# Expert blocks of 128 rows: a third part of 32 rows behind a branch of its own

## The chip, the cores and the metric

One Trainium2 chip, one of its cores. The metric is the device time of one execution in microseconds (us). PE is the tensor engine's array and PEld its weight loads, DVE is VectorE, ACT is ScalarE, POOL is GpSimd, SP is SyncE, which here issues most of the DMA.

## The reference

Two layers of a decoder in float32 over 1024 tokens of 1024 values. Layer 0 mixes with latent attention and gated DeltaNet heads, layer 1 with chunkwise retention. Each layer ends in a mixture of experts: a group of 8 out of 32 experts is picked per token, then the best two experts in it, so 2048 pairs of token and expert have to be worked on per layer.

```python
def expert_block(args):
    xs, e = args
    hid = jax.nn.silu(xs @ w_gate[e]) * (xs @ w_up[e])
    return hid @ w_down[e]
```

`w_gate[e]` and `w_up[e]` are 1024 x 512, `w_down[e]` is 512 x 1024, all float32: 2.097 MB each. The results, weighted by the router, are added up per token, and a residual and a layer norm follow. How many rows an expert gets depends on the data.

## The kernel before

The program is a row of stages with a barrier of all engines between them. For each of the two layers there are a routing stage (`route`), an expert stage (`experts`) and a stage that adds the rows up (`combine`). The tags f0 and f1 in the names of tiles are the two layers: f0r, f0e, f0w, f0k, f0c and so on.

**Blocks.** The 32 experts are worked on in their order, one block each, in places 2 to 33 of a list with `NBLK` places. A block holds up to `CAP` = 96 rows: a low part of 64 (`LOW`) and a second part of 32 (`REST`). An expert with more than 96 rows gets a further block at the list's end, in place 34 and on, with the rest of its rows. `route` works out the rows of each place on VectorE, PE and POOL and leaves the tables `token` (which rows of x to gather, `SETS` = 3 sets of 32), `dest` (where results go), `full` (one flag per place: more than 64 rows) and `expert`.

**Packing.** PE's columns are split in four groups of 32. `gate_up_low` (L3131) multiplies the two sets of 32 rows with all of gate and up: 64 calls, 128 pairs of a weight load and a matmul in the trace, since a float32 call makes two pairs. `gate_up_rest` (L3140) does the second part, 64 pairs. `down_low` (L3148) has 16 pairs and `down_rest` (L3156) 32. The last two carry the hidden rows of the block before.

**Branches.** Only PE branches. After the low gates it loads the flag `full` of the place into a register; if the flag is set it runs `gate_up_rest`, and otherwise it only counts the semaphore up. The same after `down_low`. ACT, DVE, POOL and SP run the second part's instructions for every block, on whatever stands in its tiles (the accumulators are cleared once, L3301).

**Order of the work.** PE for block p: low gates of p, second gates of p, then down of block p-1. The first four blocks are written out; a loop on the device takes three blocks a pass (one for each of `UNIT` = 3 buffers, u = 0, 1, 2) for places 6 to 32; a further loop of one block a pass takes place 33 and what overflows. In the first block of a pass PE loads the flag of the block before again as well. ACT per block: scale and shift the next block's turned rows (L3222, eight instructions), then Silu of the low part (L3229) and of the second (L3234). DVE per block: turn the next block's rows (L3261), gate times up for both parts (L3267, L3270), turn the hidden rows (L3276, L3280), scale the results of the block before (L3288, two instructions). POOL: gather the rows of the block three places on (L2670, one indirect DMA for each set), scatter the results (L3085, one for each part). PE waits before each low gates for the weights, the scaled rows and both hidden products of the block before.

**Weights.** SP asks for gate (L2929), up (L2930) and down (L2933) of a block as soon as PE has marked the block three places earlier as done, in program order on one queue. Buffer u = 1 of gate and up is called f0k or f1k, the others f0w or f1w. The first two experts' weights are asked for during routing; the next loads wait until the first block's gather has landed. After the last weights SP asks for the residual rows that `combine` needs (L2913).

## Time and profile before

| | |
|---|---|
| median of 3 runs | 3129.79 us (3127.59 to 3137.13) |
| the profiled execution's own time | 3121.79 us |
| its span in the profile | 3120.1 us, 55626 instructions |
| busy over the span | PE 90%, PEld 52%, DVE 45%, ACT 30%, POOL 25% |
| DMA over the span | 636.50 MB, mean 204 GB/s |

The profile shows one execution; its clock starts at the span's start. Busy shares are means over stages with quite different limits, so what bounds a stage is read from that stage alone. In an order of time a row gives start, duration, engine, line, operation, output and inputs, and how many alike are merged; in square brackets stands how long the engine was idle before it and what ended that. "issue" is time in which the engine waited for nothing that the profile shows. Matmuls overlap and their ends are modelled, so starts are the safer numbers. The expert stages run from 940 to 1470 us (layer 0) and from 2515 to 3061 us (layer 1).

### The profile page before, as it was taken

What the parts mean: (1) busy time and instruction counts of PE and PEld (TensorE: products, weight loads), DVE (VectorE), ACT (ScalarE), POOL (GpSimd) and SP (SyncE); (2) the same over time, 40 slices, a digit from 0 to 9 for tenths busy, and PEclk for the clock granted to TensorE, in tenths of its full rate; (3) what the DMA queues carried; (4) which work ended last, traced back from release to release, by engine and by line L of the source; (5) the groups of instructions that cost most, each with busy time, mean ns of one, the idle gap of its engine ahead of it and who ended that gap; (6) DMA issues with size and microseconds to landing.
All of it is one profiled execution on the core that took longest, in us unless ns stands there. A gap on an engine that the chain in (4) does not pass through costs nothing. (4 is left out here: it accounts for less than half of the span.)

```text
span 3120.1 us, 55626 instructions
## 1 busy us (share of the span) xinstructions
PE 2814.9 (90%) x21473; PEld 1617.3 (52%) x21474; DVE 1410.8 (45%) x3111; ACT 935.8 (30%) x1971; POOL 779.7 (25%) x1184
## 2 busy tenths in 40 slices
PE   8979999689998998988899999999799999887775
PEld 6546644377444554544466666666444455444332
DVE  4467878575562222222744444444333432322225
ACT  2134433134122222221444444444311122212212
POOL 1000010174002334232433333332100023423333
PEclk9989999799999999989999999999899999999988
DMA  8400046233239999997611011111241199999986
GB/s 310 138 14 1 1 158 200 79 98 92 90 151 370 420 421 421 422 420 318 217 51 53 29 36 53 54 53 39 94 178 35 64 389 413 405 422 420 421 369 242
DMA packets 182145, 636.50 MB, mean 204 GB/s; under 512 B 53528, under 2 KB 112783, under 8 KB 155735
## 3 DMA queue, kind: packets, MB, share of 16 engines
q1 hardware_dynamic: 151958, 584.31, 48.3%
q0 software_dynamic: 20304, 42.04, 3.5%
q10 hardware_dynamic: 9712, 7.87, 0.8%
q8 instruction: 108, 1.77, 0.2%
q14 instruction: 63, 0.51, 0.1%
HBM read 599.04 MB, written 53.40 MB: 209 GB/s over the span
## 5 line engine op out<-in xcount | busy, mean ns | idle before, releaser
L3131 PE MATMUL f1e_pgu<-f1w_gu,f1e_xT 128*32 128x256 f32 x2944 | 187.1, 406 | 71.9 <-DMA f1w_gu<-in_moe_w_up_dram 67.1
L3131 PE MATMUL f0e_pgu<-f0w_gu,f0e_xT 128*32 128x256 f32 x2816 | 178.8, 405 | 40.3 <-DMA f0w_gu<-in_moe_w_up_dram 29.0
L3131 PEld LDWEIGHTS f1e_pgu<-f1w_gu,f1e_xT 128*32 128x32 f32 x2944 | 112.4, 117 | 151.8 <-issue 96.2
L3222 ACT ACTIVATE f1e_xT<-f1e_xT,ffn_mod 128x96 f32<-128x96 f32 x272 | 101.1, 454 | 286.8 <-DVE f1e_xT L3261 286.8
L3222 ACT ACTIVATE f0e_xT<-f0e_xT,ffn_mod 128x96 f32<-128x96 f32 x264 | 98.1, 454 | 284.2 <-DVE f0e_xT L3261 284.2
L2321 PE MATMUL ret_pa<-ret_w,hT_mix 128*128 128x384 f32 x512 | 177.5, 490 | 1.9 <-PEq L3322 1.9
L543 PE MATMUL gc_pq<-hT_mix,gc_w 128*128 128x512 f32 x384 | 170.3, 603 | 0.7 <-PEq L948 0.7
L3131 PEld LDWEIGHTS f0e_pgu<-f0w_gu,f0e_xT 128*32 128x32 f32 x2816 | 107.9, 117 | 113.1 <-issue 68.4
L2309 POOL TENSOR_TENSOR ret_z<-ret_z,ret_gain 128x256 f32<-128x256 f32 x64 | 46.4, 725 | 459.3 <-DVE ret_z L2620 459.3
L3148 PE MATMUL f1e_pd<-f1w_d,f1e_hidT 128*64 128x512 f32 x528 | 125.0, 616 | 16.2 <-DVE f1e_hidT L3280 6.6
L3148 PE MATMUL f0e_pd<-f0w_d,f0e_hidT 128*64 128x512 f32 x512 | 116.9, 598 | 7.7 <-issue 3.7
L2321 PEld LDWEIGHTS ret_pa<-ret_w,hT_mix 128*128 128x128 f32 x512 | 93.3, 192 | 54.9 <-issue 3.6
L543 PEld LDWEIGHTS gc_pq<-hT_mix,gc_w 128*128 128x128 f32 x384 | 73.5, 193 | 90.8 <-issue 90.8
L2670 POOL DMA_INDIRECT f_xg<-x,f1e_idx x93 | 95.5, 1027 | 47.0 <-issue 26.8
L3267 DVE TENSOR_TENSOR f1e_hid<-f1e_hs,f1e_pgu 128x256 f32<-128x256 f32 x33 | 13.9, 421 | 202.5 <-ACT f1e_hs L3229 202.5
L2670 POOL DMA_INDIRECT f_xg<-x,f0e_idx x90 | 92.4, 1027 | 45.5 <-issue 27.1
L2560 DVE TENSOR_TENSOR ret_proj<-ret_two,mo_first 128x384 f32<-128x384 f32 x64 | 35.4, 554 | 142.1 <-PE mo_first L2321 141.3
L3261 DVE STREAM_TRANSPOSE f1e_xT<-f_xg 128x768 f32<-128x768 f32 x34 | 53.9, 1586 | 91.7 <-DMA f_xg<-x,f1e_idx 81.5
L505 POOL MEMSET gc_eps<- 128x1 f32 x1 | 0.1, 99 | 380.9 <-POOLq L948 380.9
L3267 DVE TENSOR_TENSOR f0e_hid<-f0e_hs,f0e_pgu 128x256 f32<-128x256 f32 x32 | 13.5, 421 | 173.5 <-ACT f0e_hs L3229 151.0
L2321 PE MATMUL ret_pb<-ret_wsum,ret_hsum 128*128 128x384 f32 x256 | 87.9, 487 | 1.2 <-issue 1.2
L3261 DVE STREAM_TRANSPOSE f0e_xT<-f_xg 128x768 f32<-128x768 f32 x33 | 52.7, 1597 | 78.4 <-DMA f_xg<-x,f0e_idx 65.1
(682 smaller groups left out, 5831.7 us busy)
## 6 DMA issues: line engine op xcount, KB each, us to landing
f1w_d<-in_moe_w_down_dram SPq DMA_DIRECT2D x33, 2048.0 KB
f0w_d<-in_moe_w_down_dram SPq DMA_DIRECT2D x32, 2048.0 KB
f1w_gu<-in_moe_w_gate_dram SPq DMA_DIRECT2D x23, 2048.0 KB
f1w_gu<-in_moe_w_up_dram SPq DMA_DIRECT2D x23, 2048.0 KB
f0w_gu<-in_moe_w_gate_dram SPq DMA_DIRECT2D x22, 2048.0 KB
f0w_gu<-in_moe_w_up_dram SPq DMA_DIRECT2D x22, 2048.0 KB
gc_land<-in_ada_w_dram SPq DMA_DIRECT2D x48, 512.0 KB, 5.1
f0k_gu<-in_moe_w_gate_dram SPq DMA_DIRECT2D x10, 2048.0 KB
```

Of the source, the lines that this page charges most:

```text
L505: pool.memset(eps[:, :], RMS_EPS)
L543: mm = pe.matmul(pq[u][:, half * 512:(half + 1) * 512], w[u][:, kk, :], g.hT[:, kk, half * 512:(half + 1) * 512], start=(kk == 0), stop=(k ...
L2309: pool.tensor_tensor(zb, zb, gain[:, h, :], ALU.mult).then_inc(S["gained"], 1)
L2321: mm = pe.matmul(bank[:, 0:HW], tokens[:, kk, :], weights[:, kk, :], start=(kk == 0 and not add), stop=(kk == KH - 1), skip_group_check=True)
L2560: dve.tensor_tensor(out, a, b, ALU.add).then_inc(S[done], 1)
L2670: pool.indirect_dma_start(out=self.xg[u][:, j, :], out_offset=None, in_=quarters, in_offset=bass.IndirectOffsetOnAxis(ap=places(j), axis=0 ...
L3131: mm = pe.matmul(pgu[0][q * REST:(q + 1) * REST, n * 2 * FQ:(n + 1) * 2 * FQ], xT[u][:, kk, n * REST:(n + 1) * REST], ew.gu[u][:, :, kk, q ...
L3148: mm = pe.matmul(pd[0][h * LOW:(h + 1) * LOW, :], hidT[0][:, k, :], ew.d[u][:, k, h * DH:(h + 1) * DH], start=(k == 0), stop=(k == KF - 1) ...
L3222: ins = act.activation(xT[u][:, kk, :], xT[u][:, kk, :], ACT.Identity, bias=shift[:, kk:kk + 1], scale=scale[:, kk:kk + 1])
L3261: dve.transpose(xT[u][:, :, :].rearrange("p b (j s) -> p j b s", j=SETS), xg[u][:, :, :].rearrange("p j (i b) -> p j b i", b=KD)).then_inc ...
L3267: dve.tensor_tensor(hid[0][:, :, :], hs[0][:, :, :], low_gu[:, :, FQ:2 * FQ], ALU.mult).then_inc(S["hid_a"], 1)
```

## The change

A block now holds up to 128 rows: the low part of 64 and two parts of 32, each behind a branch of its own. The table `full` has two flags per place, `dest` has three sets and `token` four. Every engine has a third part beside the second: PE a branch after the second gates and one after the second part of down, with 64 and 32 pairs behind them; ACT a third Silu, DVE a third product, a third turn of hidden rows, a third scaling; POOL a fourth gather and a third scatter for each block. The turn (L3261), the scaling and shifting (L3222) and the tiles `xg` and `xT` grow from 96 to 128 rows. SP, PE, ACT, DVE and POOL wait for the third part's semaphores beside the second's. `NBLK` falls from 57 to 51. Two more accumulators are cleared.

```diff
-SETS = 3
-CAP = LOW + REST
+SETS = 4
+CAP = LOW + 2 * REST
...
-        self.dest = g.sb(ctx, f"{tag}_dest", [P, 2, NBLK], I32)
+        self.dest = g.sb(ctx, f"{tag}_dest", [P, 3, NBLK], I32)
...
-        self.full = g.sb(ctx, f"{tag}_full", [1, NBLK], I32)
+        self.full = g.sb(ctx, f"{tag}_full", [1, 2, NBLK], I32)
...
-            for c in range(4):
-                mm = pe.matmul(pl[c * REST:(c + 1) * REST, NBLK:2 * NBLK], g.ident[:, LOW:CAP], pairf[:, :], start=True,
-                               stop=True, skip_group_check=True)
+            for i in range(2):
+                for c in range(4):
+                    mm = pe.matmul(pl[c * REST:(c + 1) * REST, (i + 1) * NBLK:(i + 2) * NBLK],
+                                   g.ident[:, LOW + i * REST:LOW + (i + 1) * REST], pairf[:, :], start=True,
+                                   stop=True, skip_group_check=True)
...
-            ts(r.full[:, :], pk[LOW:LOW + 1, 0:NBLK], 0.5, None, ALU.is_gt)
+            for i in range(2):
+                ts(r.full[:, i, :], pk[LOW + i * REST:LOW + i * REST + 1, 0:NBLK], 0.5, None, ALU.is_gt)
...
                 sp.wait_ge(S["gu_b"], nth(m, u) - UNIT)
+                sp.wait_ge(S["gu_c"], nth(m, u) - UNIT)
                 ew.load_gu(sp, u, e)
...
-                for s, (rows, parts) in enumerate(((halves, 2), (quarters, 4))):
+                for s, (rows, parts) in enumerate(((halves, 2), (quarters, 4), (quarters, 4))):
...
                 pool.wait_ge(S["yb"], nth(m, u))
+                pool.wait_ge(S["yc"], nth(m, u))
...
                 down_low(u).then_inc(S["down_a"], 1)
-                with pe.If(second > 0):
-                    down_rest(u).then_inc(S["down_b"], 1)
-                with pe.Else():
-                    pe.sem_inc(S["down_b"], 1)
+                for i, done in ((1, "down_b"), (2, "down_c")):
+                    with pe.If(second[i - 1] > 0):
+                        down_rest(u, i).then_inc(S[done], 1)
+                    with pe.Else():
+                        pe.sem_inc(S[done], 1)
 
             def is_full(m, u):
-                return pe.value_load(full[0:1, bass.ds(m, 1), u], min_val=0, max_val=1)
+                return [pe.value_load(full[0:1, i, bass.ds(m, 1), u], min_val=0, max_val=1) for i in range(2)]
...
                 reach(pe, S["hid_b"], n - 1)
+                reach(pe, S["hid_c"], n - 1)
                 gate_up_low(u).then_inc(S["gu_a"], 1)
 
             def rest_gates(u, second):
-                with pe.If(second > 0):
-                    gate_up_rest(u).then_inc(S["gu_b"], 1)
-                with pe.Else():
-                    pe.sem_inc(S["gu_b"], 1)
+                for i, done in ((1, "gu_b"), (2, "gu_c")):
+                    with pe.If(second[i - 1] > 0):
+                        gate_up_rest(u, i).then_inc(S[done], 1)
+                    with pe.Else():
+                        pe.sem_inc(S[done], 1)
...
+                act.wait_ge(S["gu_c"], n)
                 if u == 0:
                     act.sem_inc(S["gu_free"], 1)
-                reach(act, S["hid_b"], n - 1)
-                act.activation(hs[1][:, :], pgu[1][:, 0:FQ], ACT.Silu).then_inc(S["silu_b"], 1)
+                reach(act, S["hid_c"], n - 1)
+                act.activation(hs[2][:, :], pgu[2][:, 0:FQ], ACT.Silu).then_inc(S["silu_c"], 1)
...
+                dve.wait_ge(S["silu_c"], n)
+                reach(dve, S["hT_c"], n - 1)
+                dve.tensor_tensor(hid[2][:, :], hs[2][:, :], pgu[2][:, FQ:2 * FQ], ALU.mult).then_inc(S["hid_c"], 1)
...
+                reach(dve, S["down_c"], n - 1)
+                dve.wait_ge(S["hid_c"], n)
+                dve.transpose(hidT[2][:, :, :], hid[2][:, :].rearrange("p (i k) -> p k i", k=KF)).then_inc(S["hT_c"], 1)
...
-                for s, (down, done, width) in enumerate((("down_a", "ya", DH), ("down_b", "yb", DQ))):
+                for s, (down, done, width) in enumerate((("down_a", "ya", DH), ("down_b", "yb", DQ), ("down_c", "yc", DQ))):
...
-            for bank in (pgu[1], pd[1]):
+            for bank in (pgu[1], pd[1], pgu[2], pd[2]):
```

## Rows read from the trace of the kernel before

**Rows 1.** Layer 0: length, busy us (PE, PEld, DVE, ACT, POOL), PE's clock, DMA share, GB/s.

```profile
985.00:1440.00 455.00, 414.19 (x5523) 218.94 (x5517) 118.84 (x202) 100.61 (x285) 153.53 (x198) 0.96 1.01 421
```

**Rows 2.** DMA queues from 1060 to 1440 us, complete: packets, MB, share of time.

```profile
q1 hardware_dynamic: 10227, 147.77, 92.5%
q0 software_dynamic: 6384, 12.23, 8.4%
q14 instruction: 2, 0.02, 0.0%
```

**Rows 3.** PE in order of time, layer 0.

```profile
996.67 7.09 PE L3131 MATMUL f0e_pgu<-f0w_gu,f0e_xT 128*32 128x256 f32 x128
1003.58 5.01 PE L3140 MATMUL f0e_pgu<-f0w_gu,f0e_xT 128*32 128x256 f32 x64
1008.52 3.65 PE L3148 MATMUL f0e_pd<-f0w_d,f0e_hidT 128*64 128x512 f32 x16
1012.11 1.93 PE L3156 MATMUL f0e_pd<-f0w_d,f0e_hidT 128*32 128x256 f32 x32
1013.86 7.11 PE L3131 MATMUL f0e_pgu<-f0w_gu,f0e_xT 128*32 128x256 f32 x128
1022.05 3.65 PE L3148 MATMUL f0e_pd<-f0w_d,f0e_hidT 128*64 128x512 f32 x16 [1.08 <-issue]
...
1040.13 7.12 PE L3131 MATMUL f0e_pgu<-f0w_gu,f0e_xT 128*32 128x256 f32 x126 [1.50 <-issue]
...
1214.01 7.64 PE L3131 MATMUL f0e_pgu<-f0k_gu,f0e_xT 128*32 128x256 f32 x128
1221.58 3.65 PE L3148 MATMUL f0e_pd<-f0w_d,f0e_hidT 128*64 128x512 f32 x16
1225.16 7.55 PE L3131 MATMUL f0e_pgu<-f0w_gu,f0e_xT 128*32 128x256 f32 x128
```

**Rows 4.** GB/s in 40 equal slices: first 2520 to 2725 us, then 940 to 1060.

```profile
GB/s 404 415 417 415 425 432 227 396 418 428 417 433 408 424 418 416 313 412 425 420 414 428 408 428 420 425 220 393 431 413 438 417 411 423 412 431 413 428 403 417
...
GB/s 52 251 429 414 408 417 393 421 434 431 421 410 76 137 399 395 418 417 423 421 421 415 432 425 406 421 411 429 422 408 428 406 423 418 417 418 428 397 418 432
```

**Rows 5.** SP in order of time, layer 0: first and last row of 27 asked pieces.

```profile
979.63 0.33 SPq L2933 DMA_DIRECT2D f0w_d<-in_moe_w_down_dram  x1
...
1108.16 17.64 SPq L2933 DMA_DIRECT2D f0w_d<-in_moe_w_down_dram  x2
```

**Rows 6.** The gates' tile, layer 1 and layer 0: count, duration in ns, first and last start.

```profile
L3229 ACT ACTIVATE f1e_hs<-f1e_pgu x33: 357/383/385, 2533.8 to 3049.2; 128x256 f32<-128x256 f32 x33
...
L3229 ACT ACTIVATE f0e_hs<-f0e_pgu x32: 357/383/386, 961.7 to 1454.5; 128x256 f32<-128x256 f32 x32
```

**Rows 7.** DVE in order of time, layer 1: scaling of the last two blocks.

```profile
3034.75 1.02 DVE L3288 TENSOR_TENSOR f1e_y<-f1e_pd,f_gate 128x512 f32<-128x512 f32 x2 [4.21 <-PE f1e_pd L3148]
...
3055.16 1.02 DVE L3288 TENSOR_TENSOR f1e_y<-f1e_pd,f_gate 128x512 f32<-128x512 f32 x2 [2.50 <-PE f1e_pd L3148]
```

**Rows 8.** Order of time, start of layer 0's expert stage: the third gather, the first turn.

```profile
939.62 1.00 POOL L2670 DMA_INDIRECT f_xg<-x,f_token  x1 [0.30 <-DVEq L2686]
...
942.53 1.56 DVE L3261 STREAM_TRANSPOSE f0e_xT<-f_xg 128x768 f32<-128x768 f32 x1 [1.66 <-DMA f_xg<-x,f_token]
```

**Rows 9.** Order of time, layer 0's last block: the second part's steps.

```profile
1457.23 0.28 ACT L3234 ACTIVATE f0e_hs<-f0e_pgu 128x128 f32<-128x128 f32 x1 [2.36 <-PE f0e_pgu L3140]
1457.54 0.29 DVE L3270 TENSOR_TENSOR f0e_hid<-f0e_hs,f0e_pgu 128x128 f32<-128x128 f32 x1 [2.12 <-ACT f0e_hs L3234]
...
1458.29 0.36 DVE L3280 STREAM_TRANSPOSE f0e_hidT<-f0e_hid 128x128 f32<-128x128 f32 x1
...
1464.57 0.42 DVE L3288 TENSOR_TENSOR f0e_y<-f0e_pd,f_gate 128x256 f32<-128x256 f32 x1 [1.25 <-PE f0e_pd L3156]
...
1467.62 0.99 POOL L3085 DMA_INDIRECT expert_rows<-f0e_y,f0e_didx  x1 [0.30 <-issue]
```

**Rows 10.** DMA queues from 940 to 1060 us: the instruction queue.

```profile
q8 instruction: 13, 0.21, 0.7%
```

More of the change, by code:

```diff
@@ L240, in _ @@
             ch.mark(pool.tensor_scalar(g.quarter[:, :], g.tok[:, 0, 0:1], REST + 0.5, None, ALU.is_gt))
-            ch.do(pool.tensor_scalar(last[:, :], g.tok[:, 0, 0:1], CAP + 0.5, None, ALU.is_gt))
+            ch.do(pool.tensor_scalar(last[:, :], g.tok[:, 0, 0:1], LOW + REST + 0.5, None, ALU.is_gt))
             ch.do(pool.tensor_tensor(g.quarter[:, :], g.quarter[:, :], g.low_half[:, :], ALU.add))
@@ L2898, in _ @@
             ts(r.dest[:, 0, :], pl[:, 0:NBLK], 2.0, g.low_half[:, 0:1], ALU.mult, ALU.add)
-            ts(r.dest[:, 1, :], pl[:, NBLK:2 * NBLK], 4.0, g.quarter[:, 0:1], ALU.mult, ALU.add)
+            ts(r.dest[:, 1:3, :].rearrange("p s n -> p (s n)"), pl[:, NBLK:3 * NBLK], 4.0, g.quarter[:, 0:1], ALU.mult, ALU.add)
 class ResidualRows:
@@ L2957, in experts @@
         idx = [sb(f"idx{u}", [P, SETS], I32) for u in range(UNIT)]
-        didx = [sb(f"didx{u}", [P, 2], I32) for u in range(UNIT)]
+        didx = [sb(f"didx{u}", [P, 3], I32) for u in range(UNIT)]
         xg = r.xg
         xT = [sb(f"xT{u}", [P, KD, CAP]) for u in range(UNIT)]
-        hs = [sb("hs0", [P, 2, FQ]), sb("hs1", [P, FQ])]
-        hid = [sb("hid0", [P, 2, FQ]), sb("hid1", [P, FQ])]
-        hidT = [sb("hidT0", [P, KF, LOW]), sb("hidT1", [P, KF, REST])]
-        y = [[sb(f"y{u}_0", [P, DH]), sb(f"y{u}_1", [P, DQ])] for u in range(UNIT)]
-        pgu = [g.ps(ctx, f"{tag}_pgu{s}", [P, 512]) for s in range(2)]
-        pd = [g.ps(ctx, f"{tag}_pd{s}", [P, 512]) for s in range(2)]
+        hs = [sb("hs0", [P, 2, FQ]), sb("hs1", [P, FQ]), sb("hs2", [P, FQ])]
+        hid = [sb("hid0", [P, 2, FQ]), sb("hid1", [P, FQ]), sb("hid2", [P, FQ])]
+        hidT = [sb("hidT0", [P, KF, LOW]), sb("hidT1", [P, KF, REST]), sb("hidT2", [P, KF, REST])]
+        y = [[sb(f"y{u}_0", [P, DH]), sb(f"y{u}_1", [P, DQ]), sb(f"y{u}_2", [P, DQ])] for u in range(UNIT)]
+        pgu = [g.ps(ctx, f"{tag}_pgu{s}", [P, 512]) for s in range(3)]
+        pd = [g.ps(ctx, f"{tag}_pd{s}", [P, 512]) for s in range(3)]
         low_gu = pgu[0][:, :].rearrange("p (n c) -> p n c", n=2)
-        names = "xt xa gu_a gu_b silu_a silu_b hid_a hid_b hT_a hT_b down_a down_b ya yb asked left cleared gu_free d_free".split()
+        names = "xt xa gu_a gu_b gu_c silu_a silu_b silu_c hid_a hid_b hid_c hT_a hT_b hT_c down_a down_b down_c ya yb yc asked left cleared gu_free d_free".split()
         S = dict(zip(names, g.sems(ctx, tag, *names)))
@@ L3015, in experts @@
         expert = r.expert[:, :].rearrange("a (m u) -> a m u", u=UNIT)
-        full = r.full[:, :].rearrange("a (m u) -> a m u", u=UNIT)
+        full = r.full[:, :, :].rearrange("a i (m u) -> a i m u", u=UNIT)
         @block.sync
@@ L3049, in _ @@
             sp.wait_ge(S["gu_b"], nth(LAST_UNIT, KEPT))
+            sp.wait_ge(S["gu_c"], nth(LAST_UNIT, KEPT))
             kept.load(sp)
@@ L3201, in _ @@
             g.keep_warm(pe, pgu[0][:, :], 4)
-            pe.wait_ge(S["cleared"], 2)
+            pe.wait_ge(S["cleared"], 4)
             prior = None
@@ L3212, in _ @@
                 low_gates(0, tail_held(p), tail_nth(p))
-                second = pe.value_load(r.full[0:1, bass.ds(p, 1)], min_val=0, max_val=1)
+                second = [pe.value_load(r.full[0:1, i, bass.ds(p, 1)], min_val=0, max_val=1) for i in range(2)]
                 rest_gates(0, second)
@@ L3230, in silus @@
                 act.wait_ge(S["gu_b"], n)
+                reach(act, S["hid_b"], n - 1)
+                act.activation(hs[1][:, :], pgu[1][:, 0:FQ], ACT.Silu).then_inc(S["silu_b"], 1)
+                act.wait_ge(S["gu_c"], n)
                 if u == 0:
                     act.sem_inc(S["gu_free"], 1)
-                reach(act, S["hid_b"], n - 1)
-                act.activation(hs[1][:, :], pgu[1][:, 0:FQ], ACT.Silu).then_inc(S["silu_b"], 1)
+                reach(act, S["hid_c"], n - 1)
+                act.activation(hs[2][:, :], pgu[2][:, 0:FQ], ACT.Silu).then_inc(S["silu_c"], 1)
             def block_of(m, u):
@@ L3260, in turn @@
                 reach(dve, S["gu_b"], free)
+                reach(dve, S["gu_c"], free)
                 dve.transpose(xT[u][:, :, :].rearrange("p b (j s) -> p j b s", j=SETS),
@@ L3280, in hidden_turn @@
                 dve.transpose(hidT[1][:, :, :], hid[1][:, :].rearrange("p (i k) -> p k i", k=KF)).then_inc(S["hT_b"], 1)
+                reach(dve, S["down_c"], n - 1)
+                dve.wait_ge(S["hid_c"], n)
+                dve.transpose(hidT[2][:, :, :], hid[2][:, :].rearrange("p (i k) -> p k i", k=KF)).then_inc(S["hT_c"], 1)
             def gate_rows(u, used, n):
-                reach(dve, slots["stored"][u], (used - 1) * 32)
-                for s, (down, done, width) in enumerate((("down_a", "ya", DH), ("down_b", "yb", DQ))):
+                reach(dve, slots["stored"][u], (used - 1) * 48)
+                for s, (down, done, width) in enumerate((("down_a", "ya", DH), ("down_b", "yb", DQ), ("down_c", "yc", DQ))):
                     dve.wait_ge(S[down], n)
-                    if s and u == 0:
+                    if s == 2 and u == 0:
                         dve.sem_inc(S["d_free"], 1)
```

17 lines of the change are left out of this document (11 added, 6 removed).

## The prediction

> **What bounds the kernel now.** I read the stages first, then the transfer queues, then the tensor engine's order of time. The change touches the two expert stages alone. There the transfers run at their limit: in 455 us of layer 0 the DMA share is 1.01 at 421 GB/s, while PE is busy 91% [rows 1]. The weights' queue carries 147.77 MB in 380 us, 388.9 GB/s [rows 2], so an expert's three pieces of 2.097 MB cost 16.2 us. Against this stands PE: a block with over 64 rows holds it 17.2 us (996.67 to 1013.86), one without some 11.2 (1214.01 to 1225.16) [rows 3]. So runs of full blocks are bound by PE, other runs by the weights, and three buffers lie between.
>
> Where that cushion is empty decides the case. In layer 1 the rate, otherwise above 390 GB/s, falls to 227, 313 and 220 in slices of 5.1 us (the last ends at 2658); in layer 0 it falls to 76 and 137 at 976 to 982 us [rows 4] and not again. From there SP asks for 27 pieces until the second of the pair that ends the row at 1108.16 (1108.16 + 17.64 = 1125.8) [rows 5]; 27 x 2.097 MB at 388.9 GB/s take 145.6 us, and 979.6 + 145.6 = 1125.2. So until 1126 us in layer 0 (11 blocks begin there) and 2658 us in layer 1 (8 blocks) I take each us by which PE is later to be a us lost: the transfers pause, and nothing behind gives it back.
>
> Layer 0 runs 32 blocks and layer 1 runs 33, counted by Silu [rows 6]. The reference's router, evaluated on its inputs, gives 17 experts over 64 rows in layer 0, none over 96, and 10 over 64 in layer 1 with one over 96: expert 6, with 100. So exactly one block goes, and the third part runs once, in the seventh block of layer 1.
>
> **The change, part by part.** *Removed:* the last block. From the scaling of the block before it to its own, 3034.75 to 3055.16, are 20.4 us [rows 7]; what follows a last block (scatter, barrier) stays. The 6.3 MB that it loads and the residual rows queued behind them move ahead under work already there. **-20.4**
>
> *Third part of expert 6.* It lies in the stretch without cushion. A full block's gates take 996.67 to 1008.52 = 11.9 us, an empty one's 1214.01 to 1221.58 = 7.6, the second 32 rows of down 1012.11 to 1013.86 = 1.75 [rows 3]: 4.3 + 1.8. **+6.1**
>
> *Branches on PE, per block.* Added: one more register load (two in the first block of a loop pass), a branch after the gates and one after down. The trace has no second branch in a row, so I bound it. Below: after down, a branch not taken costs nothing (1221.58 to 1225.16 is 3.58 us for 16 matmuls, no gap), since PE's slow matmuls hide the sequencer; so 0.2 with a load. Above: gates without the branch are 6.91 us (996.67 to 1003.58), with one not taken 7.57, so 0.65; with a further load (1013.86 to 1022.05) 8.19, 0.6 more; 1.6 with room for the branch after down [rows 3]. I take 0.75, near the branch not taken after gates, the row most like it. It counts 11 times in layer 0's start, 8 times in layer 1's, 4 times behind layer 0's last wait for weights and once in layer 1's last block; in between the cushion hides it, and if it were gone each block there would pay too. 24 x 0.75. **+18.0**
>
> A rule speaks for less. The Trainium skill, Advanced Engine Details and Errata, Control Flow Timing, gives about 108 ns to a compare-and-branch and 51 ns to a plain one. By it a block would pay, as an estimate, 0.3 us and the sum would come out 10.8 us lower. The trace does not agree for the one branch that it shows after the gates, 0.65 us.
>
> *Start of each stage.* The fourth gather: POOL 1.3 us (1.00 and the 0.30 ahead of it), and SP's second loads and the turn of the first block wait for it. The turn grows from 768 to 1024 columns: 1.56 x 1/3 = 0.5 [rows 8]. ScalarE's eight instructions grow by 32 columns: 0.6 by a quarter of a Silu's 0.28 each, taken as 0.2, since part of each is fixed. The next block waits for the hidden rows, now also the third: Silu 0.28 and product 0.29 [rows 9]. 2.6 for each stage; 1.3 if landings hide the rest; 3.9 if the second block's own fourth gather counts too. **+5.2**
>
> *End of each stage.* Behind the last block, in series: third product 0.29, transpose 0.36, scaling 0.42, scatter 1.3 [rows 9]. 2.4 each; 1.3 if only the scatter shows. **+4.8**
>
> *Costed at nothing.* POOL issues one gather and one scatter more per block and waits for one more result; behind it stands the next gather, for which the turn on VectorE waits. Its cover is its idle time: 153.53 busy of 455 us [rows 1] are 5.5 of a block's 16.2, and 2.6 more leave half free; without it the sum would grow by what is left of 2.6 per block. VectorE (118.84) and ScalarE (100.61) [rows 1] take four and one small instructions more per block. SP waits for the third part's mark before each load, and behind that all later loads stand; the lateness is PE's, counted above. Empty sets point out of bounds, so bytes stay. Routing gains a few small products and loses columns (57 to 51), within 0.5 us either way. Two more memsets run while the first rows land.
>
> *Sum:* -20.4 + 6.1 + 18.0 + 5.2 + 4.8 = **+13.7 us**. Against the profiled execution, 3121.79 us around a span of 3120.1, that is 3135.5; its time lies 8.0 us under the median of the three runs, 3129.79, and the forecast is made on that median: **3143.5**. With branches at 0.2 and 1.6 the sum is 0.5 and 34.1: 3130 to 3164.
>
> **Rivals.**
> *Hidden branches: not slower.* Place: PE's sequencer after the gates. If it runs ahead of the array there as it does after down, branches cost 0, and the sum is -4.3: 3125.5; with starts and ends at their lower bounds, -9.1: 3120.7. It decides once a block pays under 0.18 us (24 x 0.18 = 4.3). For it: the branch after down. Against it: 0.65 us after the gates, where the queue is emptiest.
>
> *The loop is fetched anew.* PE's loop of three blocks holds 3 x 480 = 1440 loads and matmuls (256 + 128 in the gates, 32 + 64 in down); it becomes 3 x 672 = 2016. The instruction queue q8 carries 13 packets, 0.21 MB, between 940 and 1060 us [rows 10] and is not in the list from 1060 to 1440 [rows 2]: 1440 stay resident. Whether 2016 and their waits do, no row shows. If not, each pass fetches while the weights fill the engines. Price: the one gap of a first pass, 1.50 us at 1040.13 [rows 3]. At the 3 turns of the loop in the stretches without cushion, and at every second of the 24 blocks (two blocks of layer 0's first pass skip a part, one shows the gap): 4.5 + 18.0 on top, +36.2: 3166. The Trainium skill, Runtime: NRT & Kernel Launch, Instruction fetch mechanics, says PE's instruction memory holds 2048 instructions, filled in 16 KiB blocks. By that rule the loop with its waits would not stay; the packets' size (0.21 MB in 13) and the resident loop agree with it, no run here shows the limit.
>
> That the change doesn't do what it says would need an expert over 128 rows, or none over 96; the counts exclude both.
>
> **How the numbers follow.** Forecast 0.50, hidden branches 0.30, fetched loop 0.20. A measurement of this kernel can tell about 0.3%, 9.4 us. Faster needs hidden branches and also less at starts and ends than their bounds: 0.12. Within: the rest of that rival, 0.18, and the forecast's low end (a branch under some 0.55), 0.12: 0.30. Slower: 0.58. The range runs from the first rival's lower bound, a little extended, to the second's time: 3118 to 3167; the forecast's own is 3130 to 3164.
>
> **What would show it.** Right: 32 Silu groups in each layer, one run of third-part matmuls near 2625 to 2640 us; layer 1's last scaling some 20 us earlier against its first gates, less what the early blocks lose; empty gates 8.2 to 8.5 us instead of 7.6; longer dips of the transfer rate around 2555 to 2660, and new ones in layer 0 near 1028 and 1126; the first gates 2 us later after the routing. Wrong: empty gates still at 7.6 us (first rival); instruction packets through the whole of both stages and gaps at the first block of each pass (second); early blocks later without a dip in the rate, so that the cushion was there; or a POOL that no longer waits for results.

## The result, and the profile after

The changed kernel takes 3449.26 us (median of 4 runs, 3435.59 to 3449.89) against 3128.69 of the kernel before in the same comparison: a ratio of 1.1003 [1.0981, 1.1024], 320 us slower. The forecast was 3143.5 us with a range up to 3167. Its direction holds, its size is off by a factor of some 23, and the direction is luck: the terms that made the forecast slower than before are not the ones that made the kernel slower.

The page of the changed kernel, its lines of span, busy time, tensor engine, transfer rate (40 slices of 86 us) and instruction queue:

```profile
span 3447.6 us, 56884 instructions
...
PE 2919.7 (85%) x21457; PEld 1632.4 (47%) x21458; DVE 1495.7 (43%) x3302; ACT 965.9 (28%) x2025; POOL 905.3 (26%) x1307
...
PE   8989998789987776777899999999899887676665
...
GB/s 291 116 13 1 68 188 131 80 102 76 161 323 313 295 342 319 310 344 226 247 45 49 49 49 49 46 41 44 202 37 34 336 350 314 299 348 310 323 310 164
...
q8 instruction: 281, 4.60, 0.6%
```

In both expert stages the rate lies at 295 to 350 GB/s, and PE is less busy there too: the stages are bound neither by the weights nor by matmuls. Layer 0, columns as in [rows 1], and the transfer queues from 1060 to 1440 us as in [rows 2]:

```profile
985.00:1440.00 455.00, 348.31 (x4192) 165.82 (x4188) 115.49 (x211) 85.01 (x232) 157.05 (x189) 0.90 0.80 321
```

```profile
q1 hardware_dynamic: 7745, 112.74, 72.7%
q0 software_dynamic: 6624, 9.42, 7.0%
q8 instruction: 58, 0.95, 1.1%
q14 instruction: 2, 0.02, 0.0%
```

321 GB/s stand where 421 stood [rows 1], and the instruction queue q8, absent there before [rows 2], brings 58 packets of 16 kB. PE in order of time, over one turn of its loop, answers to [rows 3]:

```profile
1056.73 8.45 PE L3139 MATMUL f0e_pgu<-f0k_gu,f0e_xT 128*32 128x256 f32 x128
1072.65 6.16 PE L3157 MATMUL f0e_pd<-f0w_d,f0e_hidT 128*64 128x512 f32 x16 [7.46 <-issue]
...
1102.95 8.98 PE L3139 MATMUL f0e_pgu<-f0w_gu,f0e_xT 128*32 128x256 f32 x103 [5.01 <-issue]
...
1124.57 8.52 PE L3139 MATMUL f0e_pgu<-f0k_gu,f0e_xT 128*32 128x256 f32 x128
1134.10 4.17 PE L3148 MATMUL f0e_pgu<-f0k_gu,f0e_xT 128*32 128x256 f32 x51 [1.01 <-issue]
1138.61 1.08 PE L3148 MATMUL f0e_pgu<-f0k_gu,f0e_xT 128*32 128x256 f32 x13 [0.33 <-issue]
1140.59 3.65 PE L3157 MATMUL f0e_pd<-f0w_d,f0e_hidT 128*64 128x512 f32 x16 [0.91 <-issue]
...
1172.56 6.98 PE L3139 MATMUL f0e_pgu<-f0w_gu,f0e_xT 128*32 128x256 f32 x87 [6.06 <-issue]
```

Two things are new. At the first gates of a pass (1102.95, 1172.56) and behind the gates of an empty block (1072.65) PE stands 5 to 7.5 us with "issue" as its releaser: nothing that the profile shows keeps it. And a full block's gates take 16.0 us (1124.57 to 1140.59) instead of 11.9, at an unchanged 380 ns for one of their matmuls. The groups of PE by line show how much of it there is:

```profile
L3139 PE MATMUL f0e_pgu<-f0w_gu,f0e_xT 128*32 128x256 f32 x2816 | 195.5, 414 | 64.5 <-issue 54.4 <-DVE f0e_hid L3291 4.9 <-ACT f0e_xT L3236 3.1
L3139 PE MATMUL f1e_pgu<-f1w_gu,f1e_xT 128*32 128x256 f32 x2816 | 191.7, 411 | 73.7 <-issue 66.8 <-DVE f1e_hid L3291 3.4 <-ACT f1e_xT L3236 1.3
L3157 PE MATMUL f1e_pd<-f1w_d,f1e_hidT 128*64 128x512 f32 x512 | 150.4, 740 | 102.7 <-issue 91.6 <-DVE f1e_hidT L3304 7.5 <-DVE f1e_y L3312 3.5
L3157 PE MATMUL f0e_pd<-f0w_d,f0e_hidT 128*64 128x512 f32 x512 | 143.4, 711 | 74.5 <-issue 69.5 <-DVE f0e_y L3312 2.6 <-DVE f0e_hidT L3301 2.3
```

These four hold 282 us of "issue". The same four groups before, and the page's line of busy time:

```profile
L3131 PE MATMUL f1e_pgu<-f1w_gu,f1e_xT 128*32 128x256 f32 x2944 | 187.1, 406 | 71.9 <-DMA f1w_gu<-in_moe_w_up_dram 67.1 <-DVE f1e_hid L3270 3.1 <-ACT f1e_xT L3222 1.1
L3131 PE MATMUL f0e_pgu<-f0w_gu,f0e_xT 128*32 128x256 f32 x2816 | 178.8, 405 | 40.3 <-DMA f0w_gu<-in_moe_w_up_dram 29.0 <-DVE f0e_hid L3270 5.7 <-ACT f0e_xT L3222 3.9
L3148 PE MATMUL f1e_pd<-f1w_d,f1e_hidT 128*64 128x512 f32 x528 | 125.0, 616 | 16.2 <-DVE f1e_hidT L3280 6.6 <-issue 5.7 <-DVE f1e_y L3288 3.8
L3148 PE MATMUL f0e_pd<-f0w_d,f0e_hidT 128*64 128x512 f32 x512 | 116.9, 598 | 7.7 <-issue 3.7 <-DVE f0e_y L3288 2.0 <-DVE f0e_hidT L3276 1.8
...
PE 2814.9 (90%) x21473; PEld 1617.3 (52%) x21474; DVE 1410.8 (45%) x3111; ACT 935.8 (30%) x1971; POOL 779.7 (25%) x1184
```

They had 9.4 us of "issue", and 96.1 us of waits for the gates' and up projections' weights; those waits are gone, because the weights now come early.

A gap costs more than its own length. Behind the 7.46 us at 1072.65 the 16 matmuls of down take 6.1 us instead of 3.65, and the granted clock of that stretch is 0.58, near the lower of its two levels (0.5 is 1.2 GHz, 1.0 is 2.4 GHz); from 1119.20 to 1122.80, with no gap ahead, it is 1.00 (columns as in [rows 1]):

```profile
1072.60:1078.70 6.10, 6.05 (x16) 1.79 (x16) 0.00 (x0) 0.00 (x0) 0.00 (x0) 0.58 1.02 414
1119.20:1122.80 3.60, 3.60 (x20) 1.06 (x16) 0.48 (x2) 0.45 (x2) 0.00 (x0) 1.00 0.00 0
```

Over the whole run PE is busy 104.8 us longer (2919.7 against 2814.9) for as many matmuls, 73.2 us of it in the four groups above, which begin behind the gaps.

What the change was to do, it does. The Silu groups on the gates' tile of layer 1 and the scalings of its last two blocks, to [rows 6, 7]:

```profile
L3251 ACT ACTIVATE f1e_hs<-f1e_pgu x32: 262/278/283, 2725.8 to 3373.0; 128x128 f32<-128x128 f32 x32
```

```profile
3359.46 1.35 DVE L3312 TENSOR_TENSOR f1e_y<-f1e_pd,f_gate 128x512 f32<-128x512 f32 x3 [5.77 <-PE f1e_pd L3157]
3380.57 1.35 DVE L3312 TENSOR_TENSOR f1e_y<-f1e_pd,f_gate 128x512 f32<-128x512 f32 x3 [3.63 <-PE f1e_pd L3157]
```

Layer 1 has 32 blocks, not 33. From the first gates to the last down matmul, layer 0 takes 688.1 us (517.1 before) and layer 1 675.5 (532.2); that is 314 of the 327.5 us between the two spans.

### The profile page after: what moved, and what is told of

The parts are those of the page before. It is cut to its first block and busy times, and to the rows that moved or that the text cites. A ratio compares the mean times of both kernels' runs of the same rounds, so it can differ in the third digit from the quotient of the medians.

```text
span 3447.6 us, 56884 instructions
## 1 busy us (share of the span) xinstructions
PE 2919.7 (85%) x21457; PEld 1632.4 (47%) x21458; DVE 1495.7 (43%) x3302; ACT 965.9 (28%) x2025; POOL 905.3 (26%) x1307
## 5 line engine op out<-in xcount | busy, mean ns | idle before, releaser
L3157 PE MATMUL f1e_pd<-f1w_d,f1e_hidT 128*64 128x512 f32 x512 | 150.4, 740 | 102.7 <-issue 91.6
L3236 ACT ACTIVATE f1e_xT<-f1e_xT,ffn_mod 128x128 f32<-128x128 f32 x264 | 105.2, 481 | 396.9 <-DVE f1e_xT L3279 369.9
L3236 ACT ACTIVATE f0e_xT<-f0e_xT,ffn_mod 128x128 f32<-128x128 f32 x264 | 105.2, 480 | 363.8 <-DVE f0e_xT L3279 363.8
L3157 PE MATMUL f0e_pd<-f0w_d,f0e_hidT 128*64 128x512 f32 x512 | 143.4, 711 | 74.5 <-issue 69.5
L3157 PEld LDWEIGHTS f1e_pd<-f1w_d,f1e_hidT 128*64 128x64 f32 x512 | 52.7, 167 | 187.6 <-issue 187.6
L2670 POOL DMA_INDIRECT f_xg<-x,f1e_idx x120 | 122.7, 1022 | 56.2 <-issue 33.3
L2670 POOL DMA_INDIRECT f_xg<-x,f0e_idx x120 | 122.6, 1022 | 56.3 <-issue 35.1
L3157 PEld LDWEIGHTS f0e_pd<-f0w_d,f0e_hidT 128*64 128x64 f32 x512 | 45.1, 161 | 159.9 <-issue 159.9
L3091 POOL DMA_INDIRECT expert_rows<-f1e_y,f1e_didx x96 | 96.2, 1002 | 49.3 <-POOL f1e_didx L3100 27.3
L3091 POOL DMA_INDIRECT expert_rows<-f0e_y,f0e_didx x96 | 95.9, 999 | 49.3 <-POOL f0e_didx L3100 27.3
```

What stands on the lines that cost most here:

```text
L2670: pool.indirect_dma_start(out=self.xg[u][:, j, :], out_offset=None, in_=quarters, in_offset=bass.IndirectOffsetOnAxis(ap=places(j), axis=0 ...
L3091: pool.indirect_dma_start(out=rows, out_offset=bass.IndirectOffsetOnAxis(ap=didx[u][:, s:s + 1], axis=0), in_=y[u][s][:, :], in_offset=Non ...
L3157: mm = pe.matmul(pd[0][h * LOW:(h + 1) * LOW, :], hidT[0][:, k, :], ew.d[u][:, k, h * DH:(h + 1) * DH], start=(k == 0), stop=(k == KF - 1) ...
L3236: ins = act.activation(xT[u][:, kk, :], xT[u][:, kk, :], ACT.Identity, bias=shift[:, kk:kk + 1], scale=scale[:, kk:kk + 1])
```

## The experiments

**First round: is it the branch, the skipped code, or the loop's length?** In the compiled program PE's loop over three blocks holds 1,499 instructions before and 2,118 after. Dead branches, never taken, lengthen the loop of the kernel before and do nothing else; the runs differ only in how many matmul calls (four instructions each) stand in them:

```diff
+                with pe.If(second > 1):
+                    for c in range(28):
+                        pe.matmul(pgu[1][c % 4 * REST:(c % 4 + 1) * REST, 0:2 * FQ], xT[u][:, c // 4, LOW:CAP],
...
-                return pe.value_load(full[0:1, bass.ds(m, 1), u], min_val=0, max_val=1)
+                return pe.value_load(full[0:1, bass.ds(m, 1), u], min_val=0, max_val=2)
```

> The kernel before, with a branch that is never taken behind each of the two of a block on TensorE (after the gates, after the down part), each with one matmul call in it; the loop over three blocks grows from 1,499 to 1,535 TensorE instructions, nothing else changes. Theory F (the loop over three blocks has become longer than what TensorE keeps of its code, so that every pass fetches it anew): 3,129 to 3,150 us, and the queue of instructions (q8) quiet from 1060 to 1440 us as before. Theory B (the branches themselves cost the 320 us): 3,400 us or more already here. Theory J (a jump over a long body that isn't executed costs, however long the loop is): 3,129 to 3,150 us, as F.

Measured: 3125.97 us, 0.9992 [0.9977, 1.0007]. The branches cost nothing that can be measured; B falls.

> As the run before, but with 28 matmul calls in the dead branch of the gates and 16 in that of the down part: the loop has 2,039 TensorE instructions, and the bodies jumped over are nearly as long as in the changed kernel. F: within 20 us of the run with small dead bodies, if 2,048 is where it starts; if blocks of 256 have to lie whole, the 9 that 2,039 may touch could already be one too many, and then as the next run. J: 3,350 us or more, in step with the length of the bodies. B: as the run with small dead bodies.

Measured: 3294.94 us, 1.052 [1.0496, 1.0544].

> As the two before, with 32 and 16 calls in the dead branches: 2,087 TensorE instructions in the loop, no third part computed, no fourth gather and no third scatter. F: 3,350 us or more, with 150 or more packets on q8 beyond those of before, spread over both expert stages, 5 us or more before the first gates of each pass. J: a tenth more loss than with 2,039. B: as the run with small dead bodies. If neither this nor any dead branch costs much, the loss lies in the third part's own work on the other engines or in its transfers.

Measured: 3352.93 us, 1.0709 [1.0685, 1.0734]; q8, on the page of this run, brings 180 packets more than the 108 of before:

```profile
q8 instruction: 288, 4.72, 0.6%
```

So 224 us are lost with no third part in the kernel, by code that never runs. F holds, with its start below 2,048. J had put 2,039 higher; what rules it out are the two runs with 1,691 below.

The stub keeps everything of the change but the length of the third bodies:

```diff
-                for kk in range(KD):
-                    for q in range(4):
+                for kk in range(KD if i == 1 else 1):
+                    for q in range(4 if i == 1 else 1):
```

> The changed kernel with one matmul call in place of 32 and of 16 in the third part (it leaves out the third part of the product for expert 6 of layer 1, so 4 rows of one expert); the branches, the fourth gather, the third scatter, the third instructions of ScalarE, VectorE and GpSimd all stay, the loop has 1,566 TensorE instructions. F and J: 3,110 to 3,160 us, where my forecast of 3,143 lay. B, or a loss by the other engines' third parts and by the transfers: 3,350 us or more.

Measured: 3203.72 us, 1.0244 [1.0225, 1.0263], between all that was expected. With q8 as quiet as before (109 packets), 75 us are still lost: a second cause, and not one of code length.

**Second round: what the stub loses, and where the edge lies.** In the stub PE loads two flags a block where it loaded one. One load of their sum replaces them:

```diff
-                return [pe.value_load(full[0:1, i, bass.ds(m, 1), u], min_val=0, max_val=1) for i in range(2)]
+                return pe.value_load(full[0:1, 2, bass.ds(m, 1), u], min_val=0, max_val=2)
```

> The stub of before (it leaves out the third part of the product for expert 6 of layer 1) with one flag in place of two: VectorE adds the two flags once, TensorE loads the sum (0, 1 or 2) with one load where it loaded two, and branches on it being over 0 and over 1. Theory L (the loss of the stub, 75 us, is TensorE standing for the second load of a flag between gates and down part, 2 to 3.5 us a block): 3,110 to 3,135 us, and empty gates back at 8 us. Theory O (the loss is the waits for the third parts of the other engines, or the fourth gather and third scatter): 3,190 us or more, as the stub.

Measured: 3207.14 us, 1.0236 [1.0209, 1.0264]. L falls. The other way round, the kernel before with the small dead branches, which get a load of their own of the same flag:

> The kernel before with small dead branches, whose register now has a load of its own (the same flag loaded twice a block, four times in the first block of a pass); no third part on any engine. L: 3,180 to 3,210 us, gaps of 2 to 3.5 us between gates and down part. O: 3,126 to 3,140 us, as with one load.

Measured: 3140.15 us, 1.0018 [0.9996, 1.004]: as O, so a load is cheap. An empty block's gates in this run, 8.49 us (1136.49 to 1144.98) where 7.6 stood [rows 3]:

```profile
1136.49 7.72 PE L3131 MATMUL f0e_pgu<-f0k_gu,f0e_xT 128*32 128x256 f32 x128
1144.98 3.65 PE L3148 MATMUL f0e_pd<-f0w_d,f0e_hidT 128*64 128x512 f32 x16 [0.78 <-issue]
```

So PE does pay for the load and the branches, and the kernel hardly does. Two lengths between:

> Dead branches with 14 and 12 calls, 1,823 TensorE instructions in the loop. If the code that stays is eight blocks of 256 and a loop may touch one more than fits, 1,823 touches eight or nine: 3,126 to 3,140 us if it still stays, q8 as before; if the loss starts with any growth, a value in proportion between 3,126 (1,535) and 3,295 us (2,039), near 3,220.

Measured: 3233.96 us, 1.0351 [1.0301, 1.04].

> Dead branches with 18 and 16 calls, 1,919 TensorE instructions in the loop. With a sharp edge between 1,919 and 2,039: 3,126 to 3,140 us. With an edge below: 3,230 us or more, and q8 as in the run with 2,039.

Measured: 3261.34 us, 1.0418 [1.039, 1.0446]. The edge is below 1,823, and past it the loss of the whole kernel grows with the length.

**Third round: GpSimd, and the other arms of the branches.** What the stub still has over the run with small dead branches is work on other engines:

```diff
-        for j in range(SETS):
+        for j in range(SETS - 1):
...
-                for s, (rows, parts) in enumerate(((halves, 2), (quarters, 4), (quarters, 4))):
+                for s, (rows, parts) in enumerate(((halves, 2), (quarters, 4))):
```

> The stub with one flag, without the fourth gather and the third scatter (it leaves out the whole third part for expert 6 of layer 1); the third instructions of ScalarE and VectorE, the branches with their other arms and the 128-column tiles stay. Theory G (GpSimd's two added indirect transfers a block slow the feeding of TensorE, 72 us): 3,105 to 3,135 us, full gates back at 12 us from 15. Theory E (the other arms of the two branches, each with a semaphore's increase and a jump) and theory O (the third parts of ScalarE and VectorE, the wider tiles): 3,190 us or more, as with them.

Measured: 3122.38 us, 0.9972 [0.9956, 0.9987]. The whole second loss is gone.

```diff
-        for j in range(SETS):
-            pool.indirect_dma_start(out=self.xg[u][:, j, :], out_offset=None, in_=quarters,
+        for j in range(SETS + 2):
+            pool.indirect_dma_start(out=self.xg[u][:, j, :] if j < SETS else self.xs[u][:, j - SETS, :],
...
```

> The kernel before with two more gathers a block, of the third quarter's rows once more, into a tile that nothing reads; TensorE's code as it was (1,499). G: 3,180 to 3,210 us and full gates of 15 us, although no transfer is waited for any longer and TensorE has nothing new to do. E and O: 3,125 to 3,140 us.

Measured: 3199.61 us, 1.0235 [1.0202, 1.0269]. PE in order of time, layer 0, a full block of this run:

```profile
1092.24 7.66 PE L3133 MATMUL f0e_pgu<-f0k_gu,f0e_xT 128*32 128x256 f32 x128
1099.67 4.30 PE L3142 MATMUL f0e_pgu<-f0k_gu,f0e_xT 128*32 128x256 f32 x40
1104.31 0.64 PE L3142 MATMUL f0e_pgu<-f0k_gu,f0e_xT 128*32 128x256 f32 x5 [0.33 <-issue]
1105.73 1.50 PE L3142 MATMUL f0e_pgu<-f0k_gu,f0e_xT 128*32 128x256 f32 x19 [0.78 <-issue]
1107.16 3.65 PE L3150 MATMUL f0e_pd<-f0w_d,f0e_hidT 128*64 128x512 f32 x16
```

With PE's code untouched, a full block's gates take 14.9 us (1092.24 to 1107.16) instead of 11.9, in short bursts with "issue" between them, as in the changed kernel. The medians of the full blocks are 14.7 and 14.5 in the two layers (12.0 and 11.9 before); 17 blocks at 2.7 us and 10 at 2.6 make 72 us, about the 66 us lost. G is shown from both sides.

One thing in the expectation is not so: VectorE's turn and the next gather now wait for five landed gathers, not three. From 985 to 1440 us the turn waits 100.7 us for them (65.1 before), and PE waits 19.0 us (0.6 before) for the product that VectorE makes behind the turn. So a part of the loss may be this ordinary wait.

The third theory, E, gives the small dead branches another arm each:

```diff
+                with pe.Else():
+                    pe.sem_inc(S["gu_c"], 1)
```

> The kernel before with the small dead branches, each with another arm that raises a semaphore that nothing waits for, as in the changed kernel; 1,547 TensorE instructions. E: 3,190 us or more. G and O: 3,125 to 3,140 us.

Measured: 3131.89 us, 0.9994 [0.9981, 1.0006]. E falls.

> Dead branches with 8 and 7 calls, 1,691 TensorE instructions in the loop, to place the edge between 1,551, where q8 is quiet, and 1,823, where it isn't. If seven blocks of 256 stay (1,792 less what a loop's start is off a block): 3,125 to 3,140 us, q8 quiet. If fewer: near 3,200 us.

Measured: 3184.38 us, 1.0161 [1.014, 1.0183], all of it in one layer. Stretches inside the two loops, columns as in [rows 1]; layer 0 keeps its 420 GB/s, layer 1 does not (417 before in the same stretch):

```profile
1060.00:1440.00 380.00, 342.68 (x4606) 183.24 (x4606) 99.63 (x168) 85.31 (x240) 128.61 (x164) 0.96 1.01 420
2640.00:2940.00 300.00, 223.71 (x2764) 115.85 (x2761) 66.53 (x116) 60.45 (x170) 91.31 (x116) 0.90 0.94 382
```

The transfer queues from 2640 to 2940 us name q8; from 1060 to 1440 they don't:

```profile
q8 instruction: 51, 0.84, 1.3%
```

**Fourth round: place or size, transfer or its making, and what before pays.** The two layers run the same loop at two places of the program, so I moved it:

```diff
             g.keep_warm(pe, pgu[0][:, :], 4)
+            for c in range(18):
+                pe.matmul(pgu[0][:, 0:1], g.ident[:, :], g.ident[:, 0:1], start=True, stop=True, skip_group_check=True)
```

> The dead branches of 8 and 7 calls again (1,691 in the loop), with 18 one-column matmuls ahead of TensorE's part of each expert stage, so that every loop starts 72 and 144 instructions later. Counted in the program, the loop of layer 0 started 43 instructions behind a multiple of 256 and touched seven blocks of 256, that of layer 1 202 behind and touched eight; now it is 115 (eight) and 90 (seven). Theory S (seven blocks stay, a loop that touches eight is fetched anew each pass): the loss changes its layer, q8 runs between 1060 and 1440 us and is quiet in layer 1's loop, the time stays at 3,170 to 3,200 us. Rival (the size alone, or layer 1's own conditions): layer 0 stays quiet, layer 1 goes on losing, the same time.

Measured: 3125.51 us, 1.0003 [0.9988, 1.0018]; q8 is in neither loop:

```profile
1060.00:1440.00 380.00, 341.34 (x4526) 183.58 (x4519) 98.29 (x168) 84.94 (x240) 127.73 (x165) 0.96 1.01 420
2640.00:2940.00 300.00, 242.74 (x3120) 126.92 (x3112) 78.63 (x138) 66.63 (x190) 104.57 (x133) 0.91 1.00 417
```

Half a hit. The loss left layer 1, so the loop's place decides beside its size, and the rival falls. J falls with it: the same bodies, jumped over as often, cost nothing in three of the four loops of these two runs. The loss did not come to layer 0, so the limit is not exactly seven blocks as I count them. All loops together (lengths and starts counted in the program; us from a layer's first gates to its last down matmul in the trace):

```
kernel             loop  start behind a      end, counted       us, layer 0 and 1
                         multiple of 256     from there
before             1499    73,  232          1572, 1731         517  532
dead, small        1535   115,  114          1650, 1649         513  536
dead, 1,691        1691    43,  202          1734, 1893         519  585
the same, moved    1691   115,   90          1806, 1781         512  535
dead, 1,823        1823   199,  198          2022, 2021         576  584
dead, 1,919        1919    55,   54          1974, 1973         575  611
dead, 2,039        2039   215,   22          2254, 2061         604  621
dead, 2,087        2087    23,  214          2110, 2301         662  607
changed            2118    84,  126          2202, 2244         688  676
```

Every loop that ends by 1,806 stays (no packet of q8 in its stretch), every one from 1,893 on is fetched anew. This edge rests on two runs of one loop at two places, and what is lost past it doesn't follow the end: 145 us at 2,110 in layer 0, 75 at 2,301 in layer 1. The unit of 256 is that of the Trainium skill, Runtime: NRT & Kernel Launch, Instruction fetch mechanics; that the place counts at all agrees with it. The changed kernel's q8 brings ten packets a pass (58 in 380 us, a pass lasting 65), and its loop touches nine such blocks.

The next two take the making of the transfers apart from the transfers and from other work of GpSimd:

```diff
+        pool.memset(self.none[:, :], 4 * T).then_inc(self.none_set, 1)
...
+                                    in_offset=bass.IndirectOffsetOnAxis(ap=places(j) if j < SETS else self.none[:, :], axis=0),
```

> The kernel before with two more gathers a block whose places all lie out of bounds, so that they move no row. Theory GD (GpSimd's making of the transfers, 1 us each, holds up the feeding of TensorE): 3,180 to 3,205 us, as with two gathers that move rows. Theory GT (the small transfers themselves do it): 3,125 to 3,140 us.

Measured: 3188.4 us, 1.0201 [1.0179, 1.0223]: nearly the whole loss, though no row moves.

```diff
                 r.gather(pool, u, lambda j: idx[u][:, j:j + 1], x_dram)
+                for c in range(3):
+                    pool.tensor_scalar(spare[c][:, :], r.gate4[:, :], 2.0, None, ALU.mult)
```

> The kernel before with three operations of GpSimd on 128x256 numbers behind the gathers of a block, some 2 us, in place of the two gathers. Theory GC (any work of GpSimd, by a port that engines share, slows the stage): 3,170 us or more. GD and GT: 3,125 to 3,140 us.

Measured: 3130.2 us, 1.0007 [0.9992, 1.0022]. The groups of GpSimd, the added gathers of the run above and the added operations of this one (both layers, then layer 0):

```profile
L2673 POOL DMA_INDIRECT f_xs<-x,f_none x134 | 133.6, 997 | 40.9 <-issue 40.9
```

```profile
L3061 POOL TENSOR_SCALAR f0e_spare<-f_gate 128x256 f32<-128x256 f32 x90 | 75.6, 878 | 0.9
```

134 gathers of 1.0 us cost 60 us; 183 operations of 0.88 us cost nothing. So it is the making of indirect transfers, by GpSimd, and not GpSimd's being busy. By which path that reaches TensorE no run shows: in this run too VectorE's turn waits for the added gathers (110.3 us from 985 to 1440) and PE 18.2 us for the product behind it, and the added operations, which nothing waits for, don't take that wait apart from the bursts of "issue".

```diff
-                r.gather(pool, u, lambda j: idx[u][:, j:j + 1], x_dram)
+                r.gather(pool, u, places, x_dram, range(2))
+                with pool.If(second > 0):
+                    r.gather(pool, u, places, x_dram, range(2, SETS))
+                with pool.Else():
+                    pool.dma_start(out=r.mark[u][:, 0:1], in_=r.expert[:, 0:1]).then_inc(slots["x_in"][u], 16)
```

> The kernel before, with the third gather and the second scatter of a block in the loop behind a branch on GpSimd, taken only where the block has over 64 rows (27 of 64); where it isn't taken, a transfer of 4 bytes raises the semaphore that the others wait for. If each indirect transfer costs the stages 0.5 us (66 us for the 132 of the run with two more gathers), up to 74 fewer give back at most 37 us, less what the weights' transfers hold back anyway and what the small transfers and the branch take: 3,095 to 3,130 us. If the slow feeding only bites beyond five transfers a block: 3,125 to 3,145 us.

Measured: 3126.79 us, 0.9997 [0.9983, 1.0012] in 12 runs: no gain. PE's groups of the gates in this run:

```profile
L3153 PE MATMUL f1e_pgu<-f1w_gu,f1e_xT 128*32 128x256 f32 x2944 | 181.3, 404 | 85.0 <-DMA f1w_gu<-in_moe_w_up_dram 81.1 <-DVE f1e_hid L3292 2.3 <-ACT f1e_xT L3244 1.2
L3153 PE MATMUL f0e_pgu<-f0w_gu,f0e_xT 128*32 128x256 f32 x2816 | 171.8, 401 | 46.9 <-DMA f0w_gu<-in_moe_w_up_dram 36.9 <-DVE f0e_hid L3292 7.4 <-ACT f0e_xT L3244 1.7
```

PE waits 118.0 us for weights there, 96.1 before: what PE saves, it waits for the weights.

**Fifth round: do the two causes add up?** The edits are those of the runs above, on the changed kernel with one flag.

> The changed kernel with one flag, without the fourth gather and the third scatter (it leaves out the rows 97 to 100 of expert 6 in layer 1); TensorE's third bodies whole, 2,103 in the loop. If the two causes add up: the 224 us of the dead branches with 2,087, less the 11 us by which the stub without these transfers was faster than before, so 3,330 to 3,355 us. If they are one cause seen twice (a TensorE that waits for its code anyway doesn't feel the slower feeding): 3,400 us or more.

Measured: 3383.54 us, 1.0806 [1.0782, 1.083]. PE, layer 0, a full block:

```profile
1097.73 7.38 PE L3140 MATMUL f0e_pgu<-f0k_gu,f0e_xT 128*32 128x256 f32 x128
1104.99 4.57 PE L3149 MATMUL f0e_pgu<-f0k_gu,f0e_xT 128*32 128x256 f32 x64
1109.92 3.65 PE L3158 MATMUL f0e_pd<-f0w_d,f0e_hidT 128*64 128x512 f32 x16 [0.36 <-issue]
```

Its gates are back at 12.2 us (1097.73 to 1109.92). The medians of the full blocks are 12.9 and 14.7 in the two layers, against 15.5 in both in the changed kernel; the code is still fetched anew in this run.

> The changed kernel with one flag, and with the fourth gather and the third scatter in the loop behind a branch on GpSimd that is taken once, for expert 6 of layer 1; elsewhere a transfer of 4 bytes raises the semaphore. It computes everything. If what costs is making an indirect transfer: 3,335 to 3,365 us. If any added transfer of that queue, or the branch, costs as much: 3,400 us or more.

Measured: 3380.89 us, 1.0802 [1.078, 1.0824]: the same, so small plain transfers (118 in the place of as many indirect ones, 0.57 to 0.59 us of GpSimd each) cost nothing, and this mended version of the change is still 8% slower than before. Without the indirect transfers' making 66 to 68 us of the 320 are gone (3449 less 3383.5 and 3380.9). The code costs the rest and what the change saves besides: 3383.54 less the 3122.38 of the stub without the transfers, 261 us. With one flag the loop is 15 instructions shorter and lies elsewhere, so this split is good to some tens of us only. 261 us are more than the 224 us of 2,087 dead instructions, and both times are outside the ranges expected. At 2,087 one layer lost 145 us (662 less 517) and the other 75 (607 less 532), so the same code's price hangs on its place by more than that; whether this is the rest, is open.

No version that I ran beats the kernel before by more than 0.3%: the nearest, the stub without the transfers, leaves out the third part.

## Why the prediction was right and wrong

**The last block (-20.4): right in kind.** With both causes out of the way (the stub without the transfers) layer 1 takes 517.8 us against 532.2, 14.4 less, after all that the branches and the other engines' third parts take. The third part itself (+6.1) has no run of its own.

**Branches (+18.0): the price was right, that it is lost was not.** From the first of the low gates to the first of down, the median empty block takes 7.6 us before, 7.9 with dead branches, 8.0 to 8.1 with other arms, 8.6 with a second load and 8.7 to 8.8 in the stub without the transfers: up to 1.1 us more, within my 0.2 to 1.6. The sign of "hidden branches", empty gates still at 7.6 us, isn't there. Yet the runs measure 0.9992, 0.9994 and 1.0018, so at most some 12 us (0.4% of 3129), and nearer to none. The step that failed is the count: 24 blocks in which each us by which PE is later is lost. In the run with a second load, with as many blocks as before, the waits for weights give back what "issue" takes: 48.2 us of "issue" ahead of down (9.4 before) stand against 58.0 us of waits for weights (96.1 before):

```profile
L3131 PE MATMUL f1e_pgu<-f1w_gu,f1e_xT 128*32 128x256 f32 x2944 | 186.1, 403 | 43.7 <-DMA f1w_gu<-in_moe_w_up_dram 41.2 <-ACT f1e_xT L3232 1.1 <-DVE f1e_hid L3280 0.8
L3131 PE MATMUL f0e_pgu<-f0w_gu,f0e_xT 128*32 128x256 f32 x2816 | 175.1, 393 | 23.9 <-DMA f0w_gu<-in_moe_w_up_dram 16.8 <-DVE f0e_hid L3280 3.9 <-ACT f0e_xT L3232 1.4
L3148 PE MATMUL f1e_pd<-f1w_d,f1e_hidT 128*64 128x512 f32 x528 | 130.6, 639 | 39.3 <-issue 30.2 <-DVE f1e_hidT L3290 7.0 <-DVE f1e_y L3298 2.2
L3148 PE MATMUL f0e_pd<-f0w_d,f0e_hidT 128*64 128x512 f32 x512 | 118.4, 604 | 21.7 <-issue 18.0 <-DVE f0e_y L3298 2.0 <-DVE f0e_hidT L3286 1.8
```

The Trainium skill, Advanced Engine Details and Errata, Control Flow Timing, has 108 ns for a compare-and-branch; the estimate of 0.3 us a block made from it is near what the dead branch after the gates adds alone (0.25 us by the medians).

**GpSimd's transfers, costed at nothing: a step that failed.** The text named GpSimd's idle time as their cover and, without it, 2.6 us a block on GpSimd's own path. GpSimd's idle time is still there: it is busy 157.05 us of 455 after, 153.53 before [rows 1]. The loss came on another engine: some 67 us, or 85 by the stub with and without them (3207.14 less 3122.38), so 0.5 to 0.7 us of TensorE for each of 125 more indirect transfers (456 after, 331 before). Most of it shows as bursts of "issue" in the second gates of full blocks, a part perhaps as the wait for the turn that the text named (19.0 us in the run with two more gathers). The trace of before does not show it, since there the weights bound the stages and fewer transfers bring nothing (the conditional run). The term should have had an upper bound of its own.

**"The loop is fetched anew": the right mechanism with the wrong price, and a chance of 0.20.** q8 through both stages and gaps at the first block of each pass were named as its marks, and they are there. The failed step is the term: 1.50 us at 3 turns and at every second of 24 blocks, 22.5 us on top of the sum. The runs show some 260 us. In the changed kernel the eight later turns in each layer have gaps of 5.0 to 9.7 us, 109 us in all; behind the gates of an empty block stand 6.9 to 7.7 us in the middle block of the loop and mostly 1.5 to 3.3 in the other two, 164 us in all, part of it the branches' own. Three things were wrong in the term. The 1.50 us came from a first pass, in which the code arrives in order; that a jump back, or over a body, finds less fetched ahead is argued from the places of the gaps, not tried by itself, and these places move with the code: with one flag and without the transfers the middle block has 1.1 to 1.5 us and the turns up to 9.8. The lower clock behind a gap had no price. And I let the gaps count only where the cushion is empty, as if the weights remained the bound. With such gaps in every pass TensorE itself is the bound, the buffers stand full, and all blocks of both stages pay.

On the limit: the Trainium skill, Runtime: NRT & Kernel Launch, Instruction fetch mechanics, puts it at 2048 instructions. Here 1,691 (in one layer), 1,823, 1,919 and 2,039, all below, were fetched anew too, so it is lower in effect, between 1,806 and 1,893 counted as above. The same section of the Trainium skill calls the cost of crossing a block of 256 mostly hidden; with branches in the loop this kernel does not agree (224 us by dead code). The Trainium skill's warning there that a taken branch out of the fetched window stalls, which I did not weigh, is what [7.46 <-issue] looks like; no run shows it by itself.

**Starts and ends (+10.0):** the first gates come 8.9 us later (947.2 to 956.1), of which 7.2 lie in the routing ahead (the last product of the tokens' places at 941.6 instead of 934.5), so near 2 as expected; but runs with unchanged routing have their first gates anywhere from 944.0 to 958.3, so one trace doesn't show it, and it drowns in the rest.

**Faster, same, slower:** slower had 0.58. The range failed because its upper end was the rival's time, with 22.5 us for what costs some 260, and because GpSimd's transfers had no upper bound in it.

## What to carry to other kernels

Count the instructions of an unrolled loop before adding a branch to it, also those that never run: past the limit every pass fetches the code again, and the engine can become the bound of its stage. Where a loop lies near the limit, its place in the program decides, so some dozens of instructions ahead of it can bring or remove tens of us. And an indirect transfer made by GpSimd isn't free because GpSimd is idle: look whether another engine's stream shows "issue" in bursts while they are made. And a gap on TensorE is priced with the matmuls behind it, which ran at the lower clock here.

## What the hardware showed that I had not expected

- Dead code alone cost 224 us (1.0709) in two loops of nine passes each, at 2,087 instructions in a loop.
- The same 1,691 instructions cost 53 us in layer 1 at one place (585 against 532) and nothing at another, 72 and 144 instructions later.
- 134 indirect gathers that move no row cost 60 us; the two indirect transfers that were taken away from the five of a block, where it isn't full, brought nothing.
- Dead branches and a second load make an empty block's gates 1.0 us longer and the kernel at most 0.4%: the wait for weights takes it up.
